# A mixture-of-experts kernel: TensorE's eight turns over the experts, as a loop on the engine or written out in a row

## The chip, the cores and the metric

The kernel runs on one core of one Trainium2 chip. Five engines work side by side, each with its own instruction stream: TensorE (PE, matrix products), VectorE (DVE), ScalarE (ACT), GpSimd (POOL) and SyncE (SP), which here issues nearly all DMA transfers. They wait for each other through semaphores. The metric is the device time of one execution in microseconds, as the median over runs.

## What is computed

A decoder trunk of two layers for 256 positions of width 1024. Layer 0 is a state-space mixer with memory attention and a dense feed-forward network; layer 1 is block-sparse attention with memory attention and then a mixture of experts. The change lies in that last part:

```python
def moe_swiglu(h, w_router, w_gate, w_up, w_down):
    logits = (ht @ w_router)                          # 8 experts
    top_vals, top_idx = lax.top_k(logits, TOP_K)      # 2 of them per token
    gates = jax.nn.softmax(top_vals, axis=-1)
    ...
    g = lax.ragged_dot(xs, w_gate, group_sizes)       # 1024 -> 3584
    u = lax.ragged_dot(xs, w_up, group_sizes)
    y = lax.ragged_dot(jax.nn.silu(g) * u, w_down, group_sizes)
    y = y * gates.reshape(-1)[order][:, None].astype(y.dtype)
    out = jax.ops.segment_sum(y, tok, num_segments=t)
```

## The kernel before

The first 453 us are everything up to the experts; each engine's program for it is written out. Then come the experts. Each expert has room for 96 tokens (CAP); a turn computes one expert for the tokens that chose it. If some expert has more tokens than that, a second set of turns, the overflow path, runs under a condition at the end; in the profiled execution it doesn't.

**Items and the ring.** An expert's three weight matrices are cut into 21 items of 2 MB: gate and up parts g0 to g6 and u0 to u6, and down parts d0 to d6, in the order g0 u0 g1 u1 d0 g2 u2 d1 ... g6 u6 d5 d6. A ring of seven slots in on-chip memory holds them. SP loads an item into a slot as soon as TensorE is done with the item seven places earlier (lines 1117 and 1121, with the waits in `item_free`); so the loads for the next turn's first seven items are issued during this turn. In each turn SP also loads the gathered rows and the routing slips of an expert and stores the last expert's results. GpSimd adds the stored results onto the residual by indirect DMA in the last turn (line 1280).

**A turn on TensorE.** `expert(turn, key)` goes over 42 half items. For each it multiplies tiles of 32 tokens by 384 columns (line 959) and 32 by 128 columns (line 964) into one of the eight PSUM banks. Between items it transposes the hidden values (`flip`) and, near the end of the turn, the next expert's gathered rows (`flip_rows`; both show as line 455). Before it writes a bank it waits until the bank has been read out, and before an item until its load has landed. The counts that it waits for depend on the turn: `Turn.value` gives them as (turn number) x (uses per turn) + base, which is an expression on an engine register when the turn number is a loop variable, and a constant when it is a Python integer.

**The other engines in a turn.** ACT applies the silu to a gate part (line 1628), copies the transposed values (line 1624) and the gathered rows (line 1617), and at the end of a turn scales half of the expert's result (lines 1636, 1637). DVE multiplies by the up part (line 2114), copies the other gathered rows (line 2100) and scales the other half of the result (lines 2131, 2133).

**The loops.** SP, ACT and DVE each have a loop on the engine over the eight turns, as TensorE has (`pe.Fori`, line 1019). Nothing joins the loops but the semaphores. After the eighth turn TensorE scatters the last expert's result (lines 940, 942), DVE adds it, and SP stores the output.

Of the kernel before, what the change touches and what calls it, by code (L numbers as in the profile page):

```python
# [39 lines left out]
def trunk(nc, w, out):  # L40
# [3 lines left out]
    with ctx:  # L44
# [247 lines left out]
        uses, units = [0] * 8, {}  # L292
        fulls, full_at = [0] * 8, {}
# [122 lines left out]
        def _(pe):  # L416
# [336 lines left out]
            for n, (kind, c, j) in enumerate(fparts):  # L753
# [19 lines left out]
                if kind == "d":  # L773
                    end = c == len(FCH) - 1 and j == nf - 1
# [159 lines left out]
            def scatter(turn, key, bt, n, m):  # L934

                if n == 0 and m == 0:
                    for b in range(2):
                        pe.wait_ge(bank_free[4 + b], uses[4 + b] if bt is None else bt.value(y_base[b], 1))
                p = unit(pe, (key, "sc", n, m), (6 + m if n == 0 else 2 + m) if bt is None else 7, bt)
                mm(p[:, 0:WIDE], lhsT=PICKT[0:CAP, m * P:(m + 1) * P], rhs=YF[0:CAP, n], start=True, stop=True)  # L940
                for a in range(TG):
                    last = mm(p[:, WIDE:512], lhsT=PICKR[CAP:P, a, m * P:(m + 1) * P], rhs=YF[CAP:P, n, a * REST:(a + 1) * REST],  # L942
                              start=False, stop=(a == TG - 1), skip_group_check=True)
                ready(last, (key, "sc", n, m))
# [71 lines left out]
            def passes(key, first, end):  # L1016
                base, base_full = list(uses), list(fulls)
                y_base[:] = uses[4:6]
                with pe.Fori(first, end) as i:
                    expert(Turn(i, first), key)  # L1020
                for b in range(8):
                    assert uses[b] - base[b] == PER[key][b], (b, uses[b] - base[b])
                    uses[b] = base[b] + PER[key][b] * (end - first)
                    assert fulls[b] - base_full[b] == PER_FULL[key][b], (b, fulls[b] - base_full[b])
                    fulls[b] = base_full[b] + PER_FULL[key][b] * (end - first)
                for n, m in SC_AT.values():
                    scatter(Turn(end, first), key + "_end", None, n, m)

            pe.wait_ge(S("flag"), 1)
            over = pe.value_load(flag[0:1, 0:1], min_val=0, max_val=1)  # L1030
            passes("main", 0, NE)
            with pe.If(over > 0):
                pe.wait_ge(S("gate_zero"), 1)
                passes("over", NE, PASSES * NE)
# [1184 lines left out]
```

## Time and profile before

| | |
|---|---|
| median of 3 runs | 1450.57 us (1449.04 to 1450.86) |
| the profiled execution | 1447.47 us |
| its span, first to last instruction | 1445.7 us |
| mean granted clock of TensorE in it | 0.977 of full speed |
| TensorE busy | 1389.1 us, 96% of the span |
| products of lines 959 and 964 | 8064 each |
| bytes moved | 448.98 MB, mean 311 GB/s |

A profile shows one execution. "Busy" is time in which an engine has an instruction at work; matrix products overlap, and their ends are modelled. "Idle before" is time an engine stood ahead of an instruction, with what let it go; "issue" there means that nothing which the profile records was waited for. The granted clock is the share of full speed (2.4 GHz) that TensorE was given; 0.5 is the lower level, 1.2 GHz. A DMA share of 1 means that on average all 16 DMA engines had a packet at work; since packets overlap it can be a little over 1.

### The profile page before, as it was taken

To read this page: it belongs to the slowest core of one execution; us is meant where nothing else is said; L and a number is where in the kernel's file an instruction comes from. 1 tells how busy PE (TensorE), PEld (TensorE's weight loads), DVE (VectorE), ACT (ScalarE), POOL (GpSimd) and SP (SyncE) were. 2 spreads that over 40 slices of the span, in tenths; PEclk is the share of its full clock that TensorE was granted. 3 is DMA by queue.
4 is the path that set the end of the run, shared out by engine and by line. 5 is a ranking of instruction groups with operands and counts; after the bars stand their busy time and mean duration, and the time that the engine had idled before them with its cause. 6 is when DMAs were issued, how large, how long until landed. Compare 5 with 4: busy or idle time off the path is not lost.

```text
span 1445.7 us, 42594 instructions
## 1 busy us (share of the span) xinstructions
PE 1389.1 (96%) x19626; PEld 1292.7 (89%) x19626; DVE 356.4 (25%) x757; ACT 314.5 (22%) x584; POOL 91.2 (6%) x122
## 2 busy tenths in 40 slices
PE   8999999999999998999899899999989989998998
PEld 4787999998779998999899899989989989998996
DVE  6885565556762000000000000000000000000001
ACT  5346454445752001000100100100010010001000
POOL 1833000000202000000000000000000000000100
PEclk9999999999999999999999999999999999999998
DMA  8437899643437999999899899989989998998991
GB/s 235 148 74 291 280 343 347 248 145 117 173 113 275 383 395 390 357 395 394 323 382 395 317 374 395 389 310 394 392 322 376 396 375 324 394 394 316 355 365 36
DMA packets 205032, 448.98 MB, mean 311 GB/s; under 512 B 19986, under 2 KB 32144, under 8 KB 204752
## 3 DMA queue, kind: packets, MB, share of 16 engines
q1 hardware_dynamic: 203008, 440.93, 84.0%
q0 software_dynamic: 1280, 4.20, 1.1%
q8 instruction: 170, 2.79, 0.8%
q10 hardware_dynamic: 560, 0.94, 0.3%
q14 instruction: 14, 0.11, 0.0%
HBM read 420.65 MB, written 22.85 MB: 307 GB/s over the span
## 4 chain that ended last, share of the span: by engine, by line
PE 91%; issue 3%; DVE 2%; ACT 1%; SPq 1%; DMA 0%; POOL 0%; ACTq 0%; DVEq 0%
PE bank L964 39%; PE bank L959 24%; PE bank L433 17%; PE bank L455 3%; PE bank L498 2%; PE bank L712 1%; PE bank L537 1%; SPq L1111 1%; PE bank L461 1%; PE bank L663 1%; DVE ring L1752 1%; PE bank L638 1%; DVE ring L1827 1%; ACT work L1444 0%; PE bank L942 0%
## 5 line engine op out<-in xcount | busy, mean ns | idle before, releaser
L959 PE MATMUL bank<-ring,work 128*32 128x384 f32 x8064 | 896.4, 493 | 36.7 <-issue 36.7
L964 PE MATMUL bank<-ring,work 128*32 128x128 f32 x8064 | 908.6, 275 | 0.0
L964 PEld LDWEIGHTS bank<-ring,work 128*32 128x32 f32 x8064 | 884.2, 111 | 3.6
L959 PEld LDWEIGHTS bank<-ring,work 128*32 128x32 f32 x8064 | 324.7, 110 | 49.4 <-issue 47.9
L2114 DVE TENSOR_TENSOR work<-work,bank 128x384 f32<-128x384 f32 x56 | 31.0, 554 | 831.7 <-PE bank L964 831.7
L1624 ACT ACTIVATE work<-bank 128x384 f32<-128x384 f32 x56 | 27.5, 491 | 653.7 <-PE bank L455 653.7
L433 PE MATMUL bank<-ht_hl,fpart_hl 128*128 128x256 f32 x1056 | 128.0, 283 | 0.0
L433 PEld LDWEIGHTS bank<-ht_hl,fpart_hl 128*128 128x128 f32 x1056 | 127.5, 192 | 0.4
L1945 DVE TENSOR_TENSOR fpart_hl<-ring,fpart_hl 128x1024 fp32r<-128x1024 f32 x66 | 80.6, 1224 | 75.1 <-ACT fpart_hl L1514 74.9
L1514 ACT ACTIVATE fpart_hl<-ring 128x1024 fp32r<-128x1024 f32 x66 | 69.4, 1057 | 80.9 <-PE bank L433 80.9
L455 PE MATMUL bank<-work 128*128 128x128 f32 (+2 forms) x460 | 70.6, 284 | 9.1 <-DMA work<-in_x 6.3
L455 PEld LDWEIGHTS bank<-work 128*128 128x128 f32 (+2 forms) x460 | 49.8, 143 | 27.5 <-issue 24.0
L1628 ACT ACTIVATE work<-bank 128x384 f32<-128x384 f32 x56 | 27.5, 492 | 179.7 <-PE bank L964 179.7
L1280 POOL DMA_INDIRECT work<-results,work x4 | 6.2, 1556 | 902.9 <-DMA results<-work 892.4
L433 PE MATMUL bank<-fpart_hl,hid_hl 128*128 128x512 f32 x264 | 60.8, 389 | 0.0
L433 PEld LDWEIGHTS bank<-fpart_hl,hid_hl 128*128 128x128 f32 x264 | 49.2, 188 | 10.0
L433 PE MATMUL bank<-w_lo,ht_hl 128*128 128x512 f32 x160 | 45.0, 399 | 0.0
L433 PEld LDWEIGHTS bank<-w_lo,ht_hl 128*128 128x128 f32 x160 | 29.4, 188 | 7.1 <-issue 1.4
L1213 POOL TENSOR_TENSOR work<-ring 128x256 f32<-128x256 f32 x48 | 34.4, 746 | 12.0 <-DVE ring L1752 11.4
L1752 DVE TENSOR_TENSOR ring<-bank,ring 128x256 f32<-128x256 f32 x96 | 33.4, 416 | 5.9 <-PE bank L455 4.1
L1888 DVE TENSOR_TENSOR w_lo<-ring,w_lo 128x1024 fp32r<-128x1024 f32 x24 | 28.8, 1251 | 3.4 <-ACT w_lo L1434 3.4
L498 PE MATMUL bank<-ring,work 128*128 128x512 f32 x64 | 28.5, 598 | 0.6 <-ACT ring L1334 0.6
(267 smaller groups left out, 796.5 us busy)
## 6 DMA issues: line engine op xcount, KB each, us to landing
ring<-in_l_moe_w_gate SPq DMA_DIRECT2D x56, 2048.0 KB, 12.6
ring<-in_l_moe_w_up SPq DMA_DIRECT2D x56, 2048.0 KB, 12.3
ring<-in_l_moe_w_down SPq DMA_DIRECT2D x56, 2048.0 KB, 12.5
ring<-in_l_ffn_w_gate SPq DMA_DIRECT2D x5, 2048.0 KB, 13.0
ring<-in_l_ffn_w_up SPq DMA_DIRECT2D x5, 2048.0 KB, 13.7
ring<-in_l_ffn_w_down SPq DMA_DIRECT2D x5, 2048.0 KB, 14.7
buckets<-work SPq DMA_DIRECT2D x25, 384.0 KB, 14.1
ring<-in_l_w_in SPq DMA_DIRECT2D x4, 2048.0 KB, 8.3
```

The source lines that it names most:

```text
L433: last = mm(p, lhsT=xs[a], rhs=ws[b], start=start and q == 0, stop=stop and q == 2, **kw)
L455: return nc.tensor.transpose(o, i, ident[0:rows, 0:rows])
L498: last = mm(p[:, :], lhsT=src[:, k, m * P:(m + 1) * P], rhs=s[:, k * 512:(k + 1) * 512], start=(k == 0), stop=(k == KT - 1))
L959: last = mm(p[t0:t0 + TILE, 0:WIDE], lhsT=xs[a], rhs=w_[:, 0:WIDE], start=first, stop=done is not None, skip_group_check=True)
L964: last = mm(p[CAP:P, a * REST:(a + 1) * REST], lhsT=xs[a], rhs=w_[:, WIDE:512], start=first and a == 0, stop=done is not None, skip_group_ ...
L1213: last = g.tensor_tensor(dst[:, ri, 2 * n:2 * n + 2], prod[:, b, 2 * ri].rearrange("p (j c) -> p j c", j=2), prod[:, b, 2 * ri + 1].rearra ...
L1514: ac(FPART[:, n % NFP, 0], at(slot_of(it) * SLOT + j * PART, PART), ACT.Copy).then_inc(S("f_hi"), 1)
L1624: free(ac(AT[FLIP_AT[n] % 2].rearrange("p f t -> p (f t)"), p[:, 0:TG * P], ACT.Copy), (key, "aT", FLIP_AT[n]))
L1752: last = tt(prod[:, t % 2, q].rearrange("p (j n i) -> p j n i", j=2, n=8), fac[:, fri, 2 * n:2 * n + 2].unsqueeze(3).to_broadcast([P, 2, 8 ...
L1888: tt(lo_, x, hi_.bitcast(fp), ALU.subtract).then_inc(S(stage + "_lo"), 1)
L1945: tt(FPART[:, n % NFP, 1], at(slot_of(it) * SLOT + j * PART, PART), FPART[:, n % NFP, 0].bitcast(fp), ALU.subtract).then_inc(S("f_lo"), 1)
L2114: free(tt(HID, SG1, p[:, 0:WIDE], ALU.mult), (key, "gu", c, 1))
```

## The change

TensorE's main path is no longer a loop on the engine: the Python loop calls `expert` eight times with an integer turn number, so that the instructions of the eight turns stand one after the other in the program. Ahead of each turn the counters that the program keeps at build time (`uses`, `fulls`) are set back to what they were at the start, since `Turn` adds the share of the earlier turns itself. The overflow path on TensorE stays a loop on the engine, and so do all loops of the other engines.

```diff
             def passes(key, first, end):
                 base, base_full = list(uses), list(fulls)
                 y_base[:] = uses[4:6]
-                with pe.Fori(first, end) as i:
-                    expert(Turn(i, first), key)
+                if key == "main":
+                    for i in range(first, end):
+                        uses[:], fulls[:] = base, base_full
+                        expert(Turn(i, first), key)
+                else:
+                    with pe.Fori(first, end) as i:
+                        expert(Turn(i, first), key)
                 for b in range(8):
                     assert uses[b] - base[b] == PER[key][b], (b, uses[b] - base[b])
```

## Rows read from the trace of the kernel before

**Rows 1.** The page, busy us (share of the span) and instructions by engine.

```profile
PE 1389.1 (96%) x19626; PEld 1292.7 (89%) x19626; DVE 356.4 (25%) x757; ACT 314.5 (22%) x584; POOL 91.2 (6%) x122
```

**Rows 2.** The page, chain that ended last, shares of the span by engine.

```profile
PE 91%; issue 3%; DVE 2%; ACT 1%; SPq 1%; DMA 0%; POOL 0%; ACTq 0%; DVEq 0%
```

**Rows 3.** That chain in order of time: start us, us, what; seven such pieces.

```profile
568.96 5.21 issue
...
814.55 5.35 issue
...
1306.08 5.22 issue
```

**Rows 4.** TensorE's waits, 453.4 to 1428 us: us in total, times, longest.

```profile
PE bank L959 <- issue: 36.7, 7, 5.4
```

**Rows 5.** Windows: length, busy us (instructions) by engine, clock, DMA share, GB/s.

```profile
453.45:568.96 115.51, 115.51 (x2046) 112.36 (x2045) 9.50 (x39) 7.92 (x18) 7.95 (x8) 1.00 0.98 363
...
574.17:691.74 117.57, 117.57 (x2045) 113.87 (x2045) 7.23 (x18) 7.92 (x18) 0.00 (x0) 0.98 1.03 383
...
568.96:1428.97 860.01, 823.30 (x14315) 797.28 (x14315) 55.08 (x134) 74.51 (x161) 6.22 (x4) 0.97 0.97 359
```

**Rows 6.** Timeline of TensorE at the first back-edge: start us, us.

```profile
568.37 0.50 PE L959 MATMUL bank<-ring,work 128*32 128x384 f32 x3
...
574.16 0.86 PE L959 MATMUL bank<-ring,work 128*32 128x384 f32 x3 [5.21 <-issue]
...
578.55 0.50 PE L959 MATMUL bank<-ring,work 128*32 128x384 f32 x3
```

**Rows 7.** Windows, the first 4.13 us of the first and the second turn.

```profile
453.45:457.58 4.13, 4.13 (x78) 4.13 (x81) 2.26 (x21) 0.00 (x0) 0.68 (x1) 1.00 0.00 0
574.17:578.30 4.13, 4.13 (x41) 3.60 (x45) 0.00 (x0) 0.00 (x0) 0.00 (x0) 0.50 1.05 386
```

**Rows 8.** Timeline of ACT around the first back-edge; idle before in brackets.

```profile
569.93 0.58 ACT L1637 ACTIVATE work<-bank,work 96x384 f32<-96x384 f32 x1
570.53 1.28 ACT L1628 ACT_TABLE_LOAD   x1
581.82 0.49 ACT L1628 ACTIVATE work<-bank 128x384 f32<-128x384 f32 x1 [10.00 <-PE bank L964]
```

**Rows 9.** Timeline of DVE before the first back-edge.

```profile
563.62 0.99 DVE L2100 TENSOR_SCALAR work<-bank,work 128x96 f32<-128x96 f32 x4 [6.00 <-PE bank L455]
```

**Rows 10.** DMA queues, 820 to 937 us: packets, MB, share of 16 engines.

```profile
q8 instruction: 16, 0.26, 0.9%
```

**Rows 11.** Windows of turn 3, its parts, and the end of turn 0.

```profile
819.90:942.70 122.80, 117.58 (x2045) 113.87 (x2046) 7.87 (x19) 10.64 (x23) 0.00 (x0) 0.97 0.99 367
...
820.00:825.00 5.00, 5.00 (x58) 4.41 (x62) 0.00 (x0) 0.00 (x0) 0.00 (x0) 0.58 0.68 254
825.00:830.00 5.00, 5.00 (x100) 5.00 (x95) 0.00 (x0) 0.49 (x1) 0.00 (x0) 1.00 0.19 36
832.00:942.50 110.50, 105.49 (x1866) 102.35 (x1857) 7.87 (x19) 10.15 (x22) 0.00 (x0) 0.99 1.04 386
...
500.00:569.00 69.00, 68.96 (x1220) 66.91 (x1212) 3.78 (x10) 5.41 (x13) 0.00 (x0) 1.00 1.04 395
```

**Rows 12.** Timeline of SP's issues: start us, us at the issue.

```profile
486.46 2.18 SPq L1121 DMA_DIRECT2D ring<-in_l_moe_w_up  x1
...
814.65 0.37 SPq L1121 DMA_DIRECT2D ring<-in_l_moe_w_up  x1
827.72 0.37 SPq L1117 DMA_DIRECT2D ring<-in_l_moe_w_down  x1
```

**Rows 13.** DMA, 510 to 569 us: a queue; loads, median us to landing.

```profile
q8 instruction: 9, 0.15, 1.0%
...
ring<-in_l_moe_w_gate SPq DMA_DIRECT2D x4, 2048.0 KB, 17.8
```

**Rows 14.** DMA issues at 569 us, median us to landing.

```profile
ring<-in_l_moe_w_up SPq DMA_DIRECT2D x1, 2048.0 KB, 17.0
```

**Rows 15.** DMA queues, 1311 to 1429 us: packets, MB, share of 16 engines.

```profile
q0 software_dynamic: 576, 2.10, 8.9%
```

## Prediction

> **What bounds the kernel now.** I read the page's busy times first. TensorE (PE) is busy for 96% of the span and no other engine for more than a quarter of it [rows 1]. The chain that ended last says the same and adds a small part that is easy to pass over: 3% of the span is "issue", time in which the engine waited for nothing that the profile shows [rows 2]. 3% of 1445.7 us is some 43 us, so the next view is that chain in order of time. It has one such piece at the end of each of the first seven turns, 5.2 to 5.35 us long, the first at 568.96 us, the last at 1306.08 us [rows 3]. TensorE's waits from 453.4 us, where the turns begin, to the end of the eighth turn are this one group and no other: 7 times, 36.7 us [rows 4]. So within a turn TensorE never stands; between turns it always does.
>
> The windows cut at those points give the turns [rows 5]. The first turn, entered from straight code, lasts 115.51 us, all of it busy, at clock 1.00. The second lasts 117.57 us, all busy too, at clock 0.98. The seven turns and seven pauses from 568.96 us on last 860.01 us, which leaves (860.01-36.7)/7 = 117.6 us for each turn. A turn after a pause is thus longer by 2.1 us, for the same 2,045 matrix products.
>
> The timeline of TensorE at the first back-edge shows why [rows 6]: a group of three wide products takes 0.50 us at the end of turn 0; then come 5.21 us of nothing; the first group after it takes 0.86 us, and one takes 0.50 us again only from 578.55 us. The granted clock of 574.17 to 578.30 us is 0.50, which is 1.2 GHz, and 41 products are done in it; the same stretch of the first turn has clock 1.00, 2.4 GHz, and 78 products [rows 7]. The engine had stood for 5.2 us before the slow stretch. So a back-edge costs its pause and then half-speed work.
>
> Is the pause the branch, or a wait for another engine? The rows of ScalarE (ACT) and VectorE (DVE) around it [rows 8, 9] show the last of the gathered rows copied out by 564.61 us, before the turn ends, and the expert's results copied out of their banks by 570.51 us, 3.7 us before TensorE goes on. ACT's table load ends at 571.81 us and writes no bank. Nothing ends at 574.16 us. The page of the Trainium skill called "Runtime: NRT & Kernel Launch", section "Instruction fetch mechanics", says that a taken branch out of the instructions at hand stops the engine for a fetch. By that rule the pause goes with the branch; the trace agrees in so far as 5.2 us stand at the back-edges and nowhere else.
>
> **The change, part by part.**
>
> *The seven back-edges go.* That takes out 36.7 us of pauses [rows 4]. In the code that takes their place, a turn follows the one before as an item follows another inside a turn. Inside a turn TensorE has no idle time [rows 4, 5], so I cost the transition at nothing. From below: nothing can be gained beyond a turn that is all busy. From above: the 1.5 us that the last copy out of a bank takes after the turn's end [rows 8], if the next turn had to wait for it; that is a rival below.
>
> *The slow starts go with them.* Without a pause before it, each of turns 1 to 7 should run like turn 0. Seven turns of 115.51 us last 808.57 us against 860.01 us now [rows 5]. The difference is 51.4 us, of which 36.7 us are pauses and 14.7 us (2.1 us each) the clock. The count of products in [rows 7] gives nearly the same for one: (78-41)/78 of 4.13 us is 2.0 us.
>
> *The waits change from register values to constants,* and the loop's own register work goes. Turn 0 was busy for 115.51 of 115.51 us with its waits on registers, so there is no idle time to win: 0.
>
> *More instructions are read in straight line.* The instruction queue brings 16 packets, 0.26 MB, in the 117 us of one turn [rows 10], so a loop that goes round reads its body each time anyway, and eight turns written out read the same bytes in sequence. They come through the same DMA engines as the weights, at a share of 1%; in the last 59 us of turn 0, with the weights' queue deep, nine such packets came [rows 13] and TensorE did not stand. Cost: 0.
>
> *The weights must come faster.* This is the part that could take the gain back. One turn with its pause moves 122.80 us x 367 GB/s = 45.07 MB [rows 11]. In 115.51 us that is 390 GB/s. What can the DMA give? Over 110 us of a turn in which it is always busy (share 1.04) it gives 386 GB/s, small transfers included; in the last 69 us of turn 0, without them, 395 [rows 11]; in turn 1, busy throughout, 383 [rows 5]. So a turn's bytes need 114.1 us (395) to 117.7 us (383); I take 386, which saw the same mix: 116.8 us. Today there is room: 254 GB/s, then 36 GB/s, in the ten microseconds after a pause [rows 11]. SP's rows show the reason: the last load of a turn is issued at 814.65 us and the next at 827.72 us [rows 12], since a slot comes free when TensorE has finished the first item, and TensorE stands and then crawls. Without the pause that hole closes.
>
> The need exceeds the new turn by -1.4 to 2.2 us, by 1.3 us at the value taken, so the loads fall behind a little in each turn. What hides it is the ring of seven slots. A load issued at the end of turn 0 landed 17.0 us later [rows 14], at about 586 us. It is the seventh item of turn 1, and TensorE comes to it when it has finished six; in turn 0 that was 33.0 us after the start (453.45 to 486.46 us, when SP was let go by the sixth) [rows 12]. With turn 1 starting at 568.96 us it is needed at 602.0 us: 16 us in hand. Within turn 0 landing times had been up to 17.8 us [rows 13], so I take off 1 us: 15 us. Seven turns at 1.3 us eat 9.1 us; 5.9 us are left. In the last turn GpSimd's sums of the stored results run beside the last loads: 2.10 MB, or 8.9% of 118 us [rows 15], which is 5.4 us at 390 GB/s and 10.5 us by the share. Against 5.9 us in hand that is a stall between 0 and 4.6 us. Bytes are what the other terms go by, so I lean to the low end and take 1 us. At the worst rate, 383, seven turns eat 15.4 us, and 0.4 us plus the whole 10.5 us would show: 11 us.
>
> The Trainium skill's page "DMA: Bandwidth & Descriptors", section "Specifications", speaks against the change: it puts the limit of HBM for a core at about 358 GB/s. By it a turn would need 126 us, TensorE would wait for weights whatever its loop does, and nothing would be gained. The trace differs: 386 and 395 GB/s over 110 and 69 us [rows 11], and no wait of TensorE for a load [rows 4]. The measurement decides.
>
> *Other engines.* ACT, DVE and SP keep their loops. After a turn's end ACT has its copies and a table load, and then stands 10.0 us until TensorE ends the next turn's first item [rows 8]. Of these 10.0 us, 5.2 us and 2.1 us go and 2.7 us stay. If that cover were gone, ACT would free a bank later, but TensorE comes back to that bank only with g2, the sixth item. The closing scatter stays as it is.
>
> **The sum.** Profiled execution: 1447.47 us, its span 1445.7 us. -36.7 - 14.7 + 1.0 = -50.4 us, so 1397 us. The median of the runs shown is 1450.57 us, 3.1 us above the profiled one; 1450.57 - 50.4 = 1400.2 us. I predict 1400 us.
>
> **The rivals.**
>
> *The DMA becomes the bound.* For it: 390 GB/s are asked for and 383 to 395 were seen, and the last turn's extra traffic. Against: 15 us in hand. It decides when a turn's bytes need more than 115.5 + 15/7 = 117.7 us, a rate under 383 GB/s. With the 11 us worked out above the time is 1399.1 + 11 = 1410 us; had the ring no reserve, 1399.1 + 7 x 2.2 + 4.6 = 1419 us. Chance 0.12. A ceiling at today's mean of 367 GB/s would leave 1450 us; the rows at 386 and 395 leave it 0.01.
>
> *The pause stays under another name,* a wait at the head of a turn for the copies out of the banks. The last ends 1.5 us after the turn [rows 8]; seven times that is 10.5 us: 1410 us. Turn 0 can't exclude it, since no copies of an earlier turn stand before it; against it speak the 3.7 us between the last copy and TensorE's start. Chance 0.04. If all of the pause stays, the change doesn't do what it says: 1450 us, chance 0.02.
>
> *Slower: straight code starves of instructions.* Its place is each packet's boundary, 16 per turn, 128 in all. If each cost more than 51.4/128 = 0.4 us, the change would lose; at the price of a back-edge, 5.2 us, the seven turns' 112 packets and turn 0's 16 would add 666 us: 2065 us. Against: the present turns cross these boundaries with no pause [rows 4]. Chance 0.02.
>
> **How the numbers follow.** The forecast has the remaining 0.79. Its own range is 1396 us (no stall, and a spread like that of the runs shown) to 1405 us (the stall of 4.6 us). With the DMA's case I give 1394 to 1411 us. A measurement of this kernel can tell about 0.2%, 3 us, from no change. Faster: 0.79 + 0.12 + 0.04 = 0.95; same: 0.01 + 0.02 = 0.03; slower: 0.02.
>
> **What would show it.** Right: no "issue" piece of 5 us in the chain; turns 115.5 us apart at clock 1.00; the DMA near 390 GB/s with no hole at a turn's start; landing times growing from 17 us. Wrong: TensorE waiting for a load, most likely late in the last turn; "issue" pieces some 7 us apart, a packet's worth of work; the clock at 0.5 anywhere in the turns.

## The result and the profile after

The changed kernel takes 1414.97 us (median of 4 runs, 1409.88 to 1421.07) against 1450.71 us before: a ratio of 0.9758, 95% interval 0.9716 to 0.9799. That is 36 us faster; 50 us were forecast, and the time lies above the range of 1394 to 1411 us.

The profiled execution took 1416.91 us, its span is 1415.2 us. The page's chain that ended last, shares of the span by engine, to be set beside [rows 2]:

```profile
PE 52%; SPq 35%; DMA 3%; issue 1%; ACT 1%; ACTq 1%; DVE 0%; DVEq 0%
```

"Issue" has gone from 3% to 1%, as forecast. What is new is SP's queue with 35%: the chain now runs over the issue of loads. TensorE's waits from 453.4 us to the end of the eighth turn (us in total, times, longest), which answer [rows 4]:

```profile
PE bank L959 <- DMA ring<-in_l_moe_w_gate: 6.0, 1, 6.0
PE bank L959 <- DMA ring<-in_l_moe_w_down: 5.9, 6, 1.3
PE bank L959 <- DMA ring<-in_l_moe_w_up: 3.7, 2, 3.0
```

The seven pauses at the back-edges are gone, and TensorE waits for weights instead: 15.6 us, of which 10.9 us come in the last turn. The timeline of TensorE where the first back-edge was, to be read beside [rows 6], shows no pause and no slow group:

```profile
568.40 0.50 PE L959 MATMUL bank<-ring,work 128*32 128x384 f32 x3
...
568.72 0.50 PE L959 MATMUL bank<-ring,work 128*32 128x384 f32 x3
...
569.04 0.50 PE L959 MATMUL bank<-ring,work 128*32 128x384 f32 x3
```

Windows of 115.5 us show when the trouble begins (length, busy us by engine, clock, DMA share, GB/s; beside [rows 5] and [rows 11]). The second to the fifth turn are all busy at clock 1.00; the sixth and seventh have lost a little; the eighth has lost 11 us and some clock:

```profile
568.95:684.45 115.50, 115.50 (x2056) 112.63 (x2051) 7.86 (x19) 10.63 (x23) 0.00 (x0) 1.00 1.04 384
684.45:799.95 115.50, 115.50 (x2056) 112.63 (x2050) 7.96 (x19) 10.64 (x23) 0.00 (x0) 1.00 1.04 382
...
915.45:1030.95 115.50, 115.50 (x2055) 112.62 (x2051) 8.16 (x20) 10.64 (x23) 0.00 (x0) 1.00 1.04 383
...
1146.45:1261.95 115.50, 112.77 (x1995) 109.13 (x1988) 6.96 (x15) 9.60 (x19) 0.00 (x0) 1.00 1.03 381
1261.95:1377.45 115.50, 104.61 (x1787) 100.72 (x1789) 7.41 (x18) 9.16 (x20) 6.22 (x4) 0.96 1.04 365
```

From the second turn to the seventh the DMA is always busy now (share 1.03 to 1.04) and gives 380 to 384 GB/s, not the 386 to 395 of [rows 11]. A turn's 45.07 MB at 382 GB/s need 118.0 us, 2.5 us more than the products. By that the 15 us in hand would last 15/2.5 = 6 turns, from the second to the seventh. The first wait for a load comes a little sooner: 0.7 us in the sixth turn (1030 to 1090 us).

The account: without a wait the span would have been 1445.7 - 51.4 = 1394.3 us. It is 20.9 us more: 15.6 us of waits, and 5.3 us that I put down to half clock after the waits of the last turn. These windows of it show both (clock 0.66, 0.62 and 0.70, which is partly the level of 1.2 GHz). What these clocks lack of full speed is 0.34, 0.38 and 0.30 of 5 us, 5.1 us together; a part of it falls into the waits themselves and costs nothing, so the clock explains most of the 5.3 us and not surely all:

```profile
1345.00:1350.00 5.00, 0.78 (x17) 0.51 (x5) 0.00 (x0) 0.00 (x0) 0.78 (x1) 1.00 1.08 313
1350.00:1355.00 5.00, 3.27 (x40) 3.01 (x44) 0.00 (x0) 0.00 (x0) 2.29 (x2) 0.66 1.01 363
...
1360.00:1365.00 5.00, 2.94 (x29) 2.65 (x33) 0.00 (x0) 0.00 (x0) 0.00 (x0) 0.62 1.03 358
1365.00:1370.00 5.00, 5.00 (x71) 4.67 (x67) 0.00 (x0) 0.00 (x0) 0.00 (x0) 0.70 1.05 390
```

SP's timeline in turn 1 shows where loads that fall behind are held: at their issue. An issue that took 0.37 us [rows 12] takes up to 7 us. That the queue has no room for it is my reading; the trace doesn't record the reason:

```profile
595.39 0.48 SPq L1149 DMA_DIRECT2D work<-buckets  x1
596.11 0.39 SPq L1122 DMA_DIRECT2D ring<-in_l_moe_w_down  x1
...
602.75 6.76 SPq L1126 DMA_DIRECT2D ring<-in_l_moe_w_up  x1
```

So time from issue to landing, by which I had measured the reserve, no longer tells the whole delay of a load.

Windows of 5 us in turn 1 then show why a whole turn comes out at 382 GB/s although most of it runs at 387 or more: the rate falls for 15 us behind the issue of the small loads of slips and gathered rows.

```profile
590.00:595.00 5.00, 5.00 (x99) 5.00 (x95) 0.55 (x1) 0.00 (x0) 0.00 (x0) 1.00 1.04 386
595.00:600.00 5.00, 5.00 (x88) 4.63 (x83) 0.00 (x0) 0.10 (x1) 0.00 (x0) 1.00 1.09 344
600.00:605.00 5.00, 5.00 (x99) 5.00 (x95) 0.00 (x0) 0.88 (x2) 0.00 (x0) 1.00 1.02 259
605.00:610.00 5.00, 5.00 (x100) 5.00 (x95) 1.95 (x5) 0.00 (x0) 0.00 (x0) 1.00 1.03 341
610.00:615.00 5.00, 5.00 (x99) 5.00 (x92) 0.42 (x3) 0.00 (x0) 0.00 (x0) 1.00 1.04 388
```

Against 387 GB/s that is 5 us x (43 + 128 + 46)/387 = 2.8 us per turn, more than the whole shortfall of 2.5 us. What makes this dip (the fall of the rate for these 15 us), and what GpSimd's sums cost in the last turn, were the open questions.

### The profile page after: what moved, and what is told of

Its sections match the earlier page's. It is cut to its first block, busy times and chain, and to the rows that moved or that the text cites. A ratio compares the mean times of both kernels' runs of the same rounds, so it can differ in the third digit from the quotient of the medians.

```text
span 1415.2 us, 42393 instructions
## 1 busy us (share of the span) xinstructions
PE 1377.9 (97%) x19626; PEld 1283.9 (91%) x19626; DVE 357.2 (25%) x757; ACT 314.3 (22%) x584; POOL 91.4 (6%) x122
## 4 chain that ended last, share of the span: by engine, by line
PE 52%; SPq 35%; DMA 3%; issue 1%; ACT 1%; ACTq 1%; DVE 0%; DVEq 0%
SPq L1126 22%; PE bank L433 18%; PE bank L964 16%; PE bank L959 10%; SPq L1122 8%; DMA ring<-in_l_moe_w_up 2%; SPq L1146 2%; PE bank L455 2%; SPq L1140 1%; DMA ring<-in_l_moe_w_down 1%; PE bank L712 1%; PE bank L537 1%; ACTq L1049 1%; PE bank L663 1%; PE bank L638 1%
## 5 line engine op out<-in xcount | busy, mean ns | idle before, releaser
L959 PE MATMUL bank<-ring,work 128*32 128x384 f32 x8064 | 887.0, 488 | 15.5 <-DMA ring<-in_l_moe_w_gate 6.0
L964 PE MATMUL bank<-ring,work 128*32 128x128 f32 x8064 | 898.6, 274 | 0.0
```

What stands on the lines that cost most here:

```text
L959: last = mm(p[t0:t0 + TILE, 0:WIDE], lhsT=xs[a], rhs=w_[:, 0:WIDE], start=first, stop=done is not None, skip_group_check=True)
L964: last = mm(p[CAP:P, a * REST:(a + 1) * REST], lhsT=xs[a], rhs=w_[:, WIDE:512], start=first and a == 0, stop=done is not None, skip_group_ ...
```

## The experiments

Ratios are to the kernel before, run beside them on the same chip, with 95% intervals. All but one start from the changed kernel. A trace shows one execution, so "no wait" is said of that one. Where a kernel leaves out or alters data, its output is another.

**Without the sums in the last turn.** The edit drops the four indirect DMAs of GpSimd and VectorE's wait.

```diff
-            for r in range(2):
-                for m in range(TM):
-                    g.indirect_dma_start(XS[:, m], None, result_rows, ..., compute_op=ALU.add).then_inc(S("y_sum"), 16)
-                if r == 0:
-                    pool.wait_ge(S("y_sum"), TM * 16)
 ...
-                if key == "main":
-                    dve.wait_ge(S("y_sum"), 2 * TM * 16)
```

> The changed kernel without GpSimd's four indirect sums of the stored results in the last turn, and without VectorE's wait for them (those sums are left out of the output). Theory: the loads need about 118 us per turn (45.07 MB at the 382 GB/s seen after the change) against 115.5 us of products, so the 15 us in hand are gone by the sixth turn; the sums then cost the last turn about 10 us more and some slow clock. Without them the waits for loads of turns 5 to 7 stay, some 4 to 6 us, and the rest goes: 1401 to 1406 us. Rival 1, the sums alone are to blame: no wait for a load anywhere, 1397 to 1400 us. Rival 2, the sums do nothing: 1410 to 1420 us as the changed kernel.

Measured: 1404.61 us (1396.71 to 1407.49), ratio 0.9699 (0.9676 to 0.9721); in the profiled execution, the fastest of the five, 3.9 us of waits for loads remain. As the theory had it: without the sums the kernel is faster, and the shortfall of each turn is there without them. Both rivals fall. The medians lie 10.4 us apart, but the intervals of the two ratios just overlap, so the size of the gain is uncertain; the trace of the plain gathers below gives a better one.

```profile
PE bank L959 <- DMA ring<-in_l_moe_w_down: 3.1, 4, 1.5
...
PE bank L959 <- DMA ring<-in_l_moe_w_gate: 0.8, 2, 0.5
```

**Slips in rows of 512 bytes.** My first theory of the dip was the 16-byte packets.

```diff
-        slips = nc.dram_tensor("slips", (BLOCKS, CAP, 4), fp).ap()
+        slips = nc.dram_tensor("slips", (BLOCKS, CAP, SLIP), fp).ap()      # SLIP = 128
...
-        GC, META, SLIPS, PIDX = take_c(1), take_c(4), take_c(TM, 2, 4), take_c(1)
+        ...
+        SLIPS = at(A0, 2 * TM, SLIP).rearrange("p (m r) d -> p m r d", m=TM)
+        META, METAR = at(A0 + 2 * TM * SLIP, SLIP), at(A0 + (2 * TM + 1) * SLIP, TG, SLIP)
```

> The changed kernel with the routing slips in rows of 512 bytes in place of 16 (in HBM and on chip, read and written whole); everything is computed. Theory: in each turn the two slip loads, 192 packets of 16 bytes, hold up the weights behind them: the rate falls from 390 to about 277 GB/s for 10 us, which is 2.9 us of the 118 us that a turn's loads need. With longer rows a turn needs about 115.3 us, the reserve stays, the sums in the last turn use most of it: 1398 to 1403 us, waits for loads under 3 us in all, no dip of the rate behind the slip loads. Rival, only bytes count and small packets cost nothing (their own share of the engines' time is 0.1 us a turn): 0.1 MB more per turn, 1410 to 1421 us as the changed kernel or worse.

Measured: 1416.72 us (1411.42 to 1419.06), ratio 0.9777 (0.9751 to 0.9802): no gain. The dip is where it was (272 and 297 GB/s in the windows from 600 to 610 us). The theory fell: the size of the slips' packets is not the cause.

**Two turns per loop pass.** TensorE loops four times over two turns.

```diff
-                    for i in range(first, end):
-                        uses[:], fulls[:] = base, base_full
-                        expert(Turn(i, first), key)
+                    with pe.Fori(first, end // 2) as i:
+                        for h in range(2):
+                            uses[:], fulls[:] = base, base_full
+                            expert(Half(i, h), key)      # turn number 2 * i + h
```

> TensorE loops four times over two turns written out, so three back-edges stay. Theory: each back-edge costs 7.35 us (5.2 us pause, 2.1 us half clock) and gives the loads that time back, more than the 2 x 2.5 us that two turns fall behind, so no wait for a load: 1399 + 3 x 7.35 = 1421 us, three pieces of issue of 5.2 us. Rival 1, waits for loads come all the same: 1425 to 1436 us. Rival 2, the pause is not of the branch but a wait at each turn's head: seven waits, 1435 to 1450 us.

Measured: 1419.98 us (1419.25 to 1421.17), ratio 0.9796 (0.9774 to 0.9817), and TensorE waits for nothing but the back-edges; the chain in order of time:

```profile
686.16 5.30 issue
...
924.63 5.21 issue
...
1163.29 5.33 issue
```

The pieces start 238.5 and 238.7 us apart: two turns of 115.5 us and 7.5 to 7.7 us for a back-edge, close to the 7.35 us forecast. The pauses belong to the back-edge: four turn heads without one have none. With three pauses left the median is within 5 us of the kernel with none; no load is waited for in this trace, so each pause gives the loads the time by which they had fallen behind.

**Half of one item not loaded, in the changed kernel.** Of d6 two of four row blocks are loaded.

```diff
+                    kn = 2 if q == NI - 1 else 4
-                    sp.dma_start(slot.rearrange("p (k n) -> p k n", n=D), src).then_inc(full[e_slot(q)], 16)
+                    sp.dma_start(slot.rearrange("p (k n) -> p k n", n=D)[:, 0:kn], src[:, 0:kn]).then_inc(full[e_slot(q)], 16)
```

> The changed kernel with half of the last down item left unloaded in every turn (2 of its 4 blocks of rows; the products run on what lies in the slot, so the output is another). A turn's loads are 1.05 MB less, 2.7 us at 390 GB/s. Theory: they then need about 115.3 us, so the reserve lasts to the last turn: 1398 to 1403 us, waits for loads under 3 us in all. Rival, TensorE is held up by something else than the rate of the loads (the order of their issue, instruction fetch): 1408 to 1420 us.

Measured: 1400.10 us (1393.11 to 1402.56), ratio 0.9662 (0.9637 to 0.9688), no wait for a load. TensorE's program was not touched, so the loads alone held it up.

**The same in the kernel before**, with its loop, as a control.

> The kernel before, with its loop, with half of the last down item left unloaded in every turn (as in the earlier run on the unrolled kernel; the output is another). Theory: with the loop a turn and its pause last 122.8 us and the loads need about 118, so fewer bytes change nothing: within 0.2% of the kernel before. Rival, the loads also set the time of the loop, hidden behind its pauses: faster by 2.7 us per turn, some 1430 us.

Measured: 1449.69 us, ratio 0.9998 (0.9989 to 1.0008). With the loop the loads set nothing. The bound has moved with the change.

**Plain gathers for the sums.** GpSimd gathers the stored results into free on-chip memory with four plain indirect DMAs and adds them itself, in place of four indirect DMAs that add.

```diff
...
+                    g.indirect_dma_start(YG[:, 2 * m + r], None, result_rows, ...).then_inc(S("y_got"), 16)
+            pool.wait_ge(S("y_got"), 2 * TM * 16)
+            ...
+                    g.tensor_tensor(XS[:, m], XS[:, m], YG[:, 2 * m + r], ALU.add).then_inc(S("y_sum"), 1)
```

> The changed kernel with GpSimd's sums done another way: four plain indirect gathers of the stored results into free memory on chip, then four additions on GpSimd, in place of four indirect DMAs that add into the residual; everything is computed. Theory: the adding DMAs hold the weights' rate at some 110 GB/s for 15 us, which costs the last turn 10 to 11 us of loads; plain gathers of the same 2.1 MB cost 5.4 us at 390 GB/s, so the last turn's waits shrink by about 5 us: 1405 to 1412 us. Rival, it is the bytes and rows of these DMAs and not their adding: 1412 to 1420 us as the changed kernel.

Measured: 1412.82 us (1407.01 to 1415.11), ratio 0.9733 (0.9706 to 0.9761); its interval overlaps that of the changed kernel, so the time decides nothing. The trace shows the mechanism. First the changed kernel while the sums run, then this one while its gathers run:

```profile
1341.00:1344.00 3.00, 3.00 (x63) 3.00 (x59) 0.00 (x0) 0.00 (x0) 0.00 (x0) 1.00 1.07 255
1344.00:1347.00 3.00, 1.78 (x35) 1.51 (x25) 0.00 (x0) 0.00 (x0) 0.00 (x0) 1.00 1.05 246
```

```profile
1340.00:1345.00 5.00, 3.56 (x69) 3.32 (x65) 0.55 (x1) 0.00 (x0) 0.94 (x1) 1.00 1.04 401
1345.00:1350.00 5.00, 2.50 (x47) 2.23 (x39) 0.00 (x0) 0.00 (x0) 0.00 (x0) 1.00 1.03 397
```

While the adding DMAs run, 250 GB/s move in all; while the plain gathers run, some 400. GpSimd's queue from 1325 to 1380 us shows the price for the same bytes (packets, MB, share of 16 engines), first in the changed kernel, then here:

```profile
q0 software_dynamic: 576, 2.10, 19.3%
```

```profile
q0 software_dynamic: 576, 2.10, 9.7%
```

Of 55 us that is 10.6 us against 5.3 us: the adding DMAs hold the engines twice as long. TensorE still waited for loads with the plain gathers, 10.8 us in all and 5.2 of them at one time beside the gathers; the reserve was spent by then.

**Without the gathered rows, and without the slips.** Two runs, each without one of the small loads and without the wait for it; in the second the slips are set to zero ahead of the turns.

```diff
-                        sp.dma_start(XROW[0:CAP], buckets[bass.ds(i + 1, 1)].rearrange("e p d -> p (e d)")).then_inc(S("xrow"), 16)
```

> The changed kernel without the load of the gathered rows (384 KB per turn) and TensorE's wait for it; the slip loads stay, and each turn transposes what lies there, so the output is another. The dip of the rate behind these small loads was not changed by longer slip rows. Theory: the dip (about 10 us at 277 GB/s once per turn) is the gathered rows' own, 96 rows of 4 KB to 96 partitions, so a turn's loads need 1.0 us less for the bytes and 2.9 us less for the dip, some 114 us: 1396 to 1402 us and no dip. Rival, the dip belongs to the slip loads: it stays, only the 1.0 us of bytes goes per turn: 1405 to 1413 us.

```diff
-                        sp.dma_start(META[0:CAP], slips[bass.ds(i, 1)]....).then_inc(S("slip"), 16)
-                        sp.dma_start(METAR[CAP:P], slips[bass.ds(i, 1)]....).then_inc(S("slip"), 16)
```

> The changed kernel without the two slip loads of each turn and VectorE's wait for them (the slips read as zero, so the gate weights and the scatter are left out of the output); the load of the gathered rows stays. Theory as in the run without the gathered rows, that the dip is theirs: the dip stays, 1410 to 1420 us as the changed kernel. Rival, the dip belongs to the slip loads and their number of packets, whatever their size: it goes, 2.9 us less per turn, 1397 to 1404 us.

Measured: 1397.48 us without the rows (ratio 0.9635, 0.9603 to 0.9666) and no wait for a load; 1411.60 us without the slips (0.9740, 0.9724 to 0.9757). Turn 1 without the rows, then without the slips:

```profile
595.00:600.00 5.00, 5.00 (x99) 5.00 (x95) 0.00 (x0) 0.00 (x0) 0.00 (x0) 1.00 1.05 387
600.00:605.00 5.00, 5.00 (x88) 4.63 (x83) 0.00 (x0) 0.98 (x2) 0.00 (x0) 1.00 1.04 394
```

```profile
595.00:600.00 5.00, 5.00 (x90) 4.63 (x86) 0.00 (x0) 0.26 (x1) 0.00 (x0) 1.00 1.07 331
600.00:605.00 5.00, 5.00 (x99) 5.00 (x95) 0.00 (x0) 0.72 (x2) 0.00 (x0) 1.00 1.04 313
```

The dip goes with the gathered rows and stays without the slips, so it belongs to the rows: 384 KB, 1 us by their bytes.

**128 rows in place of 96.**

```diff
-                        sp.dma_start(XROW[0:CAP], buckets[bass.ds(i + 1, 1)].rearrange("e p d -> p (e d)")).then_inc(S("xrow"), 16)
+                            sp.dma_start(XROW, bucket_rows[bass.ds(i * CAP + CAP, P), :]).then_inc(S("xrow"), 16)
```

> The changed kernel with one edit: the gathered rows of a turn are loaded as 128 rows to 128 partitions (the 96 wanted and the next 32 in memory, which nothing uses) in place of 96 rows to 96; everything is computed. Theory 1: the dip belongs to how 96 rows spread over the 16 DMA engines, 6 partitions each against 8 in every weights load; with 128 rows they line up and the dip goes, at 0.13 MB (0.3 us) more per turn: a turn needs about 115.4 us, 1398 to 1404 us, no wait for a load before the last turn. Theory 2: it belongs to where the rows lie in HBM: the dip stays and grows by a third, 1415 to 1424 us.

Measured: 1399.40 us (1397.74 to 1400.68), ratio 0.9648 (0.9630 to 0.9666). More bytes, and 15 us less time than the changed kernel. There is no dip in turn 1, and the second to the seventh turn run at 387 to 394 GB/s. In later turns a window beside this load can be low because the engines are partly idle, the loads having caught up (294 GB/s at a share of 0.85 from 830 to 835 us). One wait of 2.2 us is left, in the last turn:

```profile
600.00:605.00 5.00, 5.00 (x91) 4.63 (x83) 0.00 (x0) 0.49 (x1) 0.00 (x0) 1.00 1.05 387
605.00:610.00 5.00, 5.00 (x99) 5.00 (x95) 0.00 (x0) 0.49 (x1) 0.00 (x0) 1.00 1.05 402
...
684.45:799.95 115.50, 115.50 (x2056) 112.62 (x2051) 7.87 (x19) 10.65 (x23) 0.00 (x0) 1.00 1.03 389
1146.45:1261.95 115.50, 115.50 (x2055) 112.63 (x2051) 7.87 (x19) 10.65 (x23) 0.00 (x0) 1.00 1.04 390
```

**96 rows from another place in HBM**, the input x.

```diff
+                        sp.dma_start(XROW[0:CAP], w["x"][0, 0:CAP, :]).then_inc(S("xrow"), 16)
```

> The changed kernel with the 96 gathered rows read from the first 96 rows of the input x instead of the kernel's own bucket tensor, to the same 96 partitions (other data, so the output is another). Theory 1, the spread over 96 partitions: the dip stays as it is, 1410 to 1420 us. Theory 2, the place in HBM that they are read from, written not long before: the dip goes, 1397 to 1404 us.

Measured: 1415.14 us (1410.31 to 1416.38), ratio 0.9751 (0.9728 to 0.9774), with the dip (291 and 280 GB/s from 600 to 610 us). Where the rows come from doesn't matter.

**64 rows.**

```diff
+                        sp.dma_start(XROW[0:64], bucket_rows[bass.ds(i * CAP + CAP, 64), :]).then_inc(S("xrow"), 16)
```

> One look at the rate: the changed kernel with only the first 64 of the 96 gathered rows loaded, to 64 partitions (the other 32 stay as they are, so the output is another). Theory, any load to fewer partitions than the weights' 128 upsets the engines behind it: with a third fewer bytes the dip in turn 1 is still there, under 340 GB/s in at least one 5 us window between 595 and 615 us (96 rows: 259; 128 rows: no window under 384). Rival, only 96 rows are odd, for 64 rows give each of 16 engines 4 as 128 give 8: no window under 375. The Trainium skill, page SBUF - State Buffer, section Door 1: The DMA port swizzle, says that partitions 0 to 63 lie on 8 of the 16 DMA ports; by it the dip stays.

Measured: 1408.65 us in a single run. The dip is there, with a third fewer bytes, so 96 is not a special number. The edit names its rows in the same way as the one with 128, so the form of the source is not the cause either:

```profile
600.00:605.00 5.00, 5.00 (x88) 4.63 (x84) 0.00 (x0) 0.49 (x1) 0.00 (x0) 1.00 1.07 337
605.00:610.00 5.00, 5.00 (x99) 5.00 (x94) 0.00 (x0) 0.49 (x1) 0.00 (x0) 1.00 1.04 299
```

Rows of 4 KB to 64 or 96 partitions slow the loads beside them, rows of 4 KB to all 128 do not; the slips, of 16 bytes, go to fewer partitions too and make no such dip by themselves (turn 1 without the rows: 387 and 394 GB/s). The Trainium skill's page "SBUF — State Buffer", section "Door 1: The DMA port swizzle", says that partitions 0 to 63 lie on 8 of the 16 DMA ports; as an estimate by that, 96 rows burden those ports with two thirds of the data. The runs agree with that in so far as 64 and 96 rows have the dip and 128 have none; no run here shows a port, so what happens inside the dip stays open.

**Both mends:** 128 rows, and plain gathers for the sums.

> Both mends in the changed kernel: 128 rows, and the sums as plain gathers with additions on GpSimd; everything is computed. By theory 1 the reserve of 15 us now stays to the last turn and the gathers take 5.4 us of it: no wait for a load, 1396 to 1401 us, faster than every full kernel so far. By theory 2 only the gathers help: 1408 to 1418 us.

Measured: 1400.31 us (1393.75 to 1401.36), ratio 0.9641 (0.9618 to 0.9664), 0.5 us of waits for a load. Once the reserve lasts, the gathers bring nothing that can be measured beyond the 128 rows. Both versions beat both kernels, by 3.5% and about 1%.

## Why the prediction was wrong

*The back-edges go: right.* 36.7 us of pauses are gone, and the run with three of them gives the price back, three pieces of 5.2 to 5.3 us.

*The slow starts go: right.* Turns 1 to 4 run without a gap at clock 1.00. The two terms together, 51.4 us, make 1399.2 us without a stall. The versions whose loads keep up, or nearly, took 1397.5, 1399.4, 1400.1 and 1400.3 us. Their runs spread over 3 to 10 us, so that the medians come so close is partly luck.

*Constants for registers, and instructions in a straight line: right*, no piece of "issue" appears within the turns.

*The weights must come faster: the mechanism was right, two terms in it were too small, and one was left out.* The prediction put the whole loss to the loads at 1 us; in the profiled execution it was 20.9 us.

The first term is the rate: "I take 386, which saw the same mix: 116.8 us". Measured are 380 to 384 GB/s, 118.0 us a turn: 2.5 us of shortfall where the prediction had 1.3. The dip behind the gathered rows, 2.8 us in turn 1, is more than this shortfall, and the shortfall goes with 128 rows or without rows. The dip could have been seen before the change: it stands inside the very 110 us that gave 386 GB/s. In turn 3 of the kernel before:

```profile
840.00:845.00 5.00, 5.00 (x99) 5.00 (x95) 0.55 (x1) 0.00 (x0) 0.00 (x0) 1.00 1.00 372
845.00:850.00 5.00, 5.00 (x99) 5.00 (x95) 0.00 (x0) 0.00 (x0) 0.00 (x0) 1.00 1.04 284
```

By the same reckoning that is 5 us x (15 + 103)/387 = 1.5 us, about half of the 2.8 us after the change, and the 1.3 us between them are about what 382 in place of 386 GB/s costs a turn (1.2 us). In those 110 us the loads had just had their hole and landed soon after their issue; in turn 1 after the change they stood in a longer queue. The loads of one matrix, median us to landing, first from 832 to 942 us before the change, then from 569 to 684 us after it:

```profile
ring<-in_l_moe_w_gate SPq DMA_DIRECT2D x7, 2048.0 KB, 12.4
```

```profile
ring<-in_l_moe_w_gate SPq DMA_DIRECT2D x7, 2048.0 KB, 20.5
```

Why the dip grows when the queue is longer is not shown.

The second term is the sums in the last turn: "Bytes are what the other terms go by, so I lean to the low end and take 1 us". By bytes they were 5.4 us, by the share of the engines' time 10.5 us. The share was right: 10.6 us in the changed kernel, 5.3 us for the same bytes gathered without adding. With both terms as measured the prediction's own reckoning gives 7 x 2.5 + 10.5 - 15 = 13 us of waits; 15.6 us were measured.

What was left out is the clock. The prediction says of a back-edge that TensorE starts again at half clock after standing, and counts no such cost after a wait for a load. The last turn has it, up to 5.3 us.

*The rival that came true* was the DMA as the bound, with a chance of 0.12 and 1410 us. Two signs that the prediction named for being wrong came with it: waits for loads late in the last turn, and a clock of 0.5 within the turns. Its stall of 11 us at the worst values was too short, and without the clock. That 1399 + 11 + 5.3 us would make the 1415 us measured is chance: in the profiled execution the stall and the clock were 20.9 us and not 16.3, and the median of the runs lies 1.9 us under the profiled execution here, where it lay 3.1 us above it before.

*Two readings and a sum in the working were off.* The 383 GB/s of turn 1 [rows 5], its worst rate, is not the rate of a DMA that is always busy: from 580 to 585 us of that turn it moved 281 GB/s at a share of 0.82. That it lies so near the rate measured is luck. The 17.8 us of [rows 13], with which the 15 us in hand are reckoned, is a median of four loads and not the longest landing time. And the case without a reserve should have carried the sums' whole 10.5 us in place of 4.6, which makes 1425 us.

The other rivals didn't come: no wait for copies out of the banks, no starving for instructions. The 358 GB/s that the Trainium skill's page "DMA: Bandwidth & Descriptors", section "Specifications", gives as the limit of HBM for a core was not the limit of this one: 380 to 394 GB/s held for whole turns, with one core at work.

## What to carry to other kernels

When an edit takes pauses from the engine that sets the time, ask what recovers in those pauses. A rate that the stream behind it shows in a stretch with slack can fall when the slack goes, here from 386 to 382 GB/s, and 1% of a turn, taken seven times, was enough to matter. Look at such a stream in windows of a few microseconds: a dip behind a small transfer can cost more than its bytes, and filling the transfer up to all 128 partitions can be cheaper than sending less. Where a reserve covers a shortfall, divide the one by the other to see in which pass it ends, and count the clock that a wait costs beside the wait.

## What the runs showed that was not expected

A load of 96 rows of 4 KB among weight loads costs 2.8 us of DMA time beyond the 1 us of its own bytes; with 128 rows of the same kind the rate in turn 1 stays at 384 GB/s or more. The size of the slips' packets, 16 or 512 bytes, made no difference.

The kernel written out varies more from run to run: 1409.88 to 1421.07 us in four runs, against 1449.04 to 1450.93 us before. Its waits for loads are not the whole reason, for versions whose profiled execution has no such wait vary nearly as much: 1391.94 to 1401.62 us without the rows, 1393.11 to 1402.56 us with half of d6. There the mean granted clock goes with the time: 0.997 and 0.991 for the two ends of the first, 0.995 and 0.989 for those of the second. Why the clock differs between runs is not shown.
